# Prefix products taken by contraction block with both token halves, squares on ScalarE in a ring of four, the running sum on VectorE, own tokens behind both sums

## Chip, cores and metric

The kernel runs on all 8 cores of one Trainium2 chip. Each core runs the same program on its own 128 tokens and one sample token; no core waits for another. The time is device microseconds of the slowest core. Engines are called PE (TensorE), DVE (VectorE), ACT (ScalarE), POOL (GpSimd) and SP (SyncE, which here only issues transfers).

## What is computed

One layer of a hybrid decoder, in float32, with D_MODEL 1024, 1024 prompt tokens and 8 sample tokens:

```python
h = rmsnorm(x, g_mix)
z = h @ w_in                                   # 1024 x 2048
q, k, v, lru_x, lru_g, sc_b, sc_c, sc_u = jnp.split(z, cuts, axis=-1)
a_out = attn_prompt(q, k, v, sinks)            # window of 128 keys
xc, _ = causal_conv(lru_buf, lru_x, lru_conv_w)
hseq, h_last = rglru(xc + lru_conv_b, h0, ...) # recurrence over all tokens before
b_out = hseq * gelu(lru_g)
c_out = sc_b * causal_conv(sc_buf, sc_c * sc_u, sc_conv_w)
x = x + concat(rmsnorm(a_out), rmsnorm(b_out), rmsnorm(c_out)) @ w_out
up = rmsnorm(x, g_ffn) @ w_up                  # 1024 x 5632
x = x + (silu(conv3(g)) * conv3(u)) @ w_down   # then a final rmsnorm
```

with `rmsnorm(x, g) = x * rsqrt(mean(x * x) + eps) * g`. Only `lru_x`, 256 of the 2048 columns of `w_in`, is needed for the tokens ahead of a core's own, because the recurrence runs over them.

## The kernel before

Features lie on the 128 partitions (`KD` = 8 contraction blocks), tokens in the free dimension. Each core has `xp`, the `PRE` = 892 tokens ahead of its own, and `xl`, `LOC` = 134 columns of own tokens, halo and sample. The work goes in stages: the prefix stage (`lru_x` for 892 tokens and for the own ones), the mix stage (projections `Z_JOBS`, gates, attention, convolutions), the output projection, the up projection with its convolution, the down projection and the final norm. Every engine has its own program, written out by hand in order, and they meet through semaphores.

The change is in the prefix stage. The matmuls there keep float32's accuracy with three one-pass products: weights and activations are split into a rounded high part (`lxw_hi`, `xp_hi`, by ACT) and the rest (`lxw_lo`, `xp_lo`, by DVE), and PE sums high x high, high x low, low x high. The 892 tokens are two halves `t` of `PT` = 446 columns, since a bank of PSUM holds 512. Before, everything goes by half: `XP_PIECES` loads half 0 of all blocks and then half 1; `xp_high(t, k)` and `xp_low(t, k)` split one block of one half; `lx_jobs(t, ks)` multiplies (6 matmuls a block) into banks 2t and 2t + 1.

The norm of the prefix tokens is applied to the products afterwards (`lx_evac`, `kv_evac`), so it needs the sum of squares over 1024 features. For half 0 POOL squares each piece as it lands and DVE adds up the eight blocks (`sq_tree(0)`); for half 1 ACT squares all at once (3568 columns) and DVE adds again (`sq_tree(1)`). `sum_p(t)` on PE adds over the partitions, and ACT makes the inverse root (`rstd`). The own tokens are normed before their products: ACT squares `xl` into `sq_l`, POOL adds its blocks up, PE sums, ACT makes `rstd_l`, DVE makes `hl` in eight instructions. POOL also makes `hk`, the last `KPRE` = 126 prefix tokens times the gain, for the products of `k` and `v`.

After the prefix products PE multiplies `hl` with the two units of `lru_x` weights (`blocks`, 2 x 8 matmuls in plain float32, each two records in the trace), with `sum_p(1)` between the units, and goes on to `z_job`, `gates` and so on in the order `MIX_ORDER`. Weights of all stages come as 512 KB units through 15 slots; units 2 to 6 go into free early slots at once, and from unit 7 on they go into slots that lie over `xp_hi` and `xp_lo`, so they wait:

```python
elif u == EARLY_SLOTS:
    sp.wait_ge(lx_done, 2 * LX)
```

`lx_done` is 4 when the last prefix matmuls are done, and 6 when the own tokens' are.

## Time and profile before

| | |
|---|---|
| runs | 233.19, 233.21, 239.31 us; median 233.21 |
| profiled execution | 232.52 us |
| its span on core 7, the slowest | 230.7 us (cores 227.9 to 230.7) |
| busy on core 7 | PE 203.3 us (88%), DVE 187.9 (81%), ACT 154.1 (67%), POOL 54.8 (24%) |
| read from HBM | 52.13 MB, 230 GB/s over the span |

The span goes from the first to the last instruction of a core; the execution's own time lies around it. A busy PE is not PE at its peak: a matmul is counted busy at either clock, and its end overlaps the next. Line numbers are those of the kernel before. `region_a` is the memory that holds `xp` and the squares in this stage and later tiles afterwards; `early_slots` and `late_slots` are the weight slots.

### The profile page before, as it was taken

The page shows a single profiled execution, that of the slowest core. Times are in us where ns is not written, and L with a number is a line of the kernel's source. Part 1 is how long each engine was busy: PE and PEld are TensorE (multiplying, and loading weights), DVE is VectorE, ACT ScalarE, POOL GpSimd, SP SyncE. Part 2 cuts the span into 40 slices and gives each one's busy share as a digit, 9 for nine tenths or more (in the row PEclk, how much of TensorE's full clock was granted, in tenths as well). Part 3 has the DMA queues.
Part 4 walks back from the last instruction along what each step waited for, and adds up shares of the span by engine and source line. Part 5 has one row for each costly group of instructions (what it writes and reads, how often), then busy time and mean ns, then how long its engine had stood idle before and what let it go on. Part 6 is the DMA issues. An engine that isn't in the chain of part 4 may idle for free.

```text
span 230.7 us, 4616 instructions; the slowest of 8 cores (227.9 to 230.7 us)
## 1 busy us (share of the span) xinstructions
PE 203.3 (88%) x1700; PEld 185.4 (80%) x1700; DVE 187.9 (81%) x369; ACT 154.1 (67%) x328; POOL 54.8 (24%) x93
## 2 busy tenths in 40 slices
PE   0497879999999799899799999999999897999990
PEld 0296659996587789799688999999999896899990
DVE  0599999397099798899679999799998999999612
ACT  2486380806889992657479788969888795978001
POOL 2384760000004000000001121212211230059941
PEclk9999999999999999999999999999999999798886
DMA  5999940899944525517899999999999992295002
GB/s 101 258 333 297 339 169 0 269 285 322 382 122 173 182 95 179 183 36 194 202 347 317 342 330 342 346 300 298 327 339 334 332 333 117 59 333 208 0 0 92
DMA packets 18181, 53.19 MB, mean 231 GB/s; under 512 B 3024, under 2 KB 5840, under 8 KB 18160
## 3 DMA queue, kind: packets, MB, share of 16 engines
q1 hardware_dynamic: 17872, 52.70, 70.9%
q8 instruction: 13, 0.21, 0.4%
q10 hardware_dynamic: 288, 0.20, 0.3%
q14 instruction: 8, 0.07, 0.2%
HBM read 52.13 MB, written 0.90 MB: 230 GB/s over the span
## 4 chain that ended last, share of the span: by engine, by line
DVE 44%; PE 31%; ACT 15%; DMA 4%; issue 3%; SPq 1%; DVEq 0%; ACTq 0%
DVE late_slots_low L1060 10%; PE psum L1193 9%; PE psum L1451 8%; DVE early_slots_low L1060 8%; ACT highs L690 5%; PE psum L1456 4%; DMA region_a<-in_xp 4%; DVE xp_lo L840 4%; DVE region_a L1119 3%; DVE region_a L1126 3%; DVE psum L1110 3%; PE psum L1257 2%; PE psum L1206 2%; DVE lxw_lo L836 2%; DVE hl L873 2%
## 5 line engine op out<-in xcount | busy, mean ns | idle before, releaser
L1429 PE MATMUL psum<-h_high_low,highs 128*128 128x264 f32 x248 | 37.8, 295 | 1.7 <-DVE region_a L1126 0.7
L1060 DVE TENSOR_TENSOR late_slots_low<-late_slots,highs 128x1024 bf16<-128x1024 f32 (+1 forms) x32 | 38.7, 1217 | 0.0
L690 ACT ACTIVATE highs<-late_slots 128x1024 fp32r<-128x1024 f32 (+1 forms) x32 | 33.1, 1046 | 1.9 <-DMA late_slots<-in_w_down 1.9
L1429 PEld LDWEIGHTS psum<-h_high_low,highs 128*128 128x128 f32 x248 | 32.0, 189 | 2.3 <-issue 1.4
L1060 DVE TENSOR_TENSOR early_slots_low<-early_slots,highs 128x1024 bf16<-128x1024 f32 (+1 forms) x28 | 32.8, 1199 | 0.0
L1451 PE MATMUL psum<-y_high_low,highs 128*128 128x260 f32 x176 | 30.1, 314 | 2.0 <-DVE y_high_low L1150 2.0
L690 ACT ACTIVATE highs<-early_slots 128x1024 fp32r<-128x1024 f32 (+1 forms) x28 | 28.2, 1037 | 0.6 <-PE psum L1400 0.5
L1451 PEld LDWEIGHTS psum<-y_high_low,highs 128*128 128x128 f32 x176 | 25.2, 212 | 2.4 <-DVE y_high_low L1150 2.4
L500 POOL TENSOR_TENSOR region_a<-region_a 128x129 f32<-128x129 f32 x20 | 8.6, 428 | 75.6 <-ACT region_a L788 75.6
L1206 PE MATMUL psum<-xp_hi,lxw_hi 128*128 128x446 f32 x32 | 11.1, 427 | 9.2 <-ACT xp_hi L547 7.6
L1193 PE MATMUL psum<-hl,late_slots 128*128 128x134 f32 x128 | 16.3, 279 | 0.0
L1193 PEld LDWEIGHTS psum<-hl,early_slots 128*128 128x128 f32 x128 | 15.4, 189 | 0.9 <-issue 0.7
L1193 PE MATMUL psum<-hl,early_slots 128*128 128x134 f32 x128 | 15.9, 278 | 0.0
L1193 PEld LDWEIGHTS psum<-hl,late_slots 128*128 128x128 f32 x128 | 15.2, 189 | 0.8 <-issue 0.8
L1206 PEld LDWEIGHTS psum<-xp_hi,lxw_hi 128*128 128x128 f32 x32 | 6.7, 212 | 10.4 <-issue 7.9
L784 ACT ACTIVATE region_a<-psum,const 128x128 f32<-128x128 f32 x44 | 14.1, 388 | 0.0
L1119 DVE SCALAR_TENSOR_TENSOR region_a<-psum,const,region_a 128x128 f32<-128x128 f32 x44 | 13.2, 341 | 0.6 <-ACT region_a L784 0.6
L1206 PE MATMUL psum<-xp_lo,lxw_hi 128*128 128x446 f32 x32 | 10.4, 411 | 3.3 <-DVE xp_lo L840 3.2
L1126 DVE SCALAR_TENSOR_TENSOR region_a<-psum,const,region_a 128x129 f32<-128x129 f32 x44 | 13.2, 341 | 0.0
L840 DVE SCALAR_TENSOR_TENSOR xp_lo<-region_a,const,xp_hi 128x446 fp32r<-128x446 f32 x16 | 12.0, 801 | 1.0 <-ACT xp_hi L547 1.0
L836 DVE TENSOR_TENSOR lxw_lo<-early_slots,lxw_hi 128x512 fp32r<-128x512 f32 x4 | 6.3, 1599 | 7.9 <-ACT lxw_hi L541 7.9
L547 ACT ACTIVATE xp_hi<-region_a,const 128x446 fp32r<-128x446 f32 x16 | 9.8, 659 | 4.1 <-DMA region_a<-in_xp 4.1
(217 smaller groups left out, 440.1 us busy)
## 6 DMA issues: line engine op xcount, KB each, us to landing
early_slots<-in_w SPq DMA_DIRECT2D x33, 512.0 KB, 9.0
late_slots<-in_w SPq DMA_DIRECT2D x33, 512.0 KB, 8.5
late_slots<-in_w_down SPq DMA_DIRECT2D x9, 448.0 KB, 7.6
early_slots<-in_w_down SPq DMA_DIRECT2D x7, 448.0 KB, 7.3
region_a<-in_xp SPq DMA_DIRECT2D x7, 446.0 KB, 11.5
late_slots<-in_w_down SPq DMA_DIRECT2D x6, 512.0 KB, 7.8
early_slots<-in_w SPq DMA_DIRECT2D x4, 256.0 KB, 8.4
early_slots<-in_w_down SPq DMA_DIRECT2D x2, 512.0 KB, 6.6
```

The source lines that it names most:

```text
L547: nc.scalar.activation(xp_hi[:, k, half(t)], xp[:, k, half(t)], ACT.Copy, scale=gain_mix[:, k:k + 1]).then_inc(xp_hi_ready, 1)
L690: nc.scalar.activation(high(u), slot(u)[:, 0:unit_len(u)], ACT.Copy).then_inc(high_ready, 1)
L784: nc.scalar.activation(taps[:, j, 0:OWN], bank[j % UP_BANKS][:, 0:OWN], ACT.Copy, scale=ffn_cw[:, j, 0:1]).then_inc(up_begun, 1)
L836: V.tensor_tensor(lxw_lo[:, u, cols], slot(u)[:, cols], lxw_hi[:, u, cols].bitcast(F32), ALU.subtract).then_inc(lxw_lo_ready, 1)
L840: V.scalar_tensor_tensor(out=xp_lo[:, k, half(t)], in0=xp[:, k, half(t)], scalar=gain_mix[:, k:k + 1], in1=xp_hi[:, k, half(t)].bitcast(F3 ...
L1060: V.tensor_tensor(low(u), slot(u)[:, 0:unit_len(u)], high(u).bitcast(F32), ALU.subtract).then_inc(low_ready, 1)
L1119: V.scalar_tensor_tensor(out=t[:, 0:OWN], in0=x[:, 1:1 + OWN], scalar=ffn_cw[:, j, 1:2], in1=t[:, 0:OWN], op0=ALU.mult, op1=ALU.add).then_ ...
L1126: V.scalar_tensor_tensor(out=t[:, 0:OWN + 1], in0=x[:, 2:3 + OWN], scalar=ffn_cw[:, j, 2:3], in1=t[:, 0:OWN + 1], op0=ALU.mult, op1=ALU.ad ...
L1193: ins = mm(out, slot(u)[:, k * P:(k + 1) * P], x(k), start=(k == 0), stop=(k == n - 1))
L1206: ins = mm(bank[LX * t + u][:, 0:PT], a[:, u, w], b[:, k, half(t)], start=(k == i == 0), stop=(k == KD - 1 and i == 2))
L1429: mm(ps[:, 0:2 * SW], high(u)[:, k * P:(k + 1) * P], h2_hl[:, k, :, :].rearrange("p h t -> p (h t)"), start=(k == 0), stop=False)
L1451: mm(ps[:, 0:2 * YW], high(u)[:, (k - lo) * P:(k - lo + 1) * P], y_hl[:, k, :, :].rearrange("p h t -> p (h t)"), start=(k == 0), stop=False)
```

## The change

The prefix stage goes by contraction block. A block is loaded, rounded and split with all 892 tokens in one instruction (block 0 still in halves), and PE runs its 12 matmuls with each operand pair over both halves. ACT squares every block into a ring of four (`SQ_RING`, in place of eight blocks of 446); DVE adds each to a running sum in `rstd_p` as it comes (`sq_add`). DVE also takes over POOL's tree of `sq_l` (`sq_l_tree`) and `hk`. Both `sum_p` come behind the last prefix product, and the own tokens behind both. ACT makes `rstd_l` behind its last square. PE runs ten matmuls of `ones` and `ident` (`WARM`) into bank 7 while it waits for the first block.

```diff
-XP_PIECES = ((0, 0, 1), (0, 1, 2), (0, 2, 4), (0, 4, 6), (0, 6, 8), (1, 0, 2), (1, 2, 4), (1, 4, 6), (1, 6, 8))
+XP_PIECES = ((0, 1, 0, PT), (0, 1, PT, PRE), (1, 2, 0, PRE), (2, 3, 0, PRE), (3, 4, 0, PRE), (4, 6, 0, PRE), (6, 8, 0, PRE))
+SQ_RING = 4
+WARM = 10
...
             load_lx(0, 0)
             load_xp(0)
             load_lx(1, 0)
-            load_xp(1)
-            load_xp(2)
+            for i in range(1, 5):
+                load_xp(i)
             load_lx(0, 1)
             load_lx(1, 1)
-            load_xp(3)
-            load_xp(4)
             load_xp(5)
             sp.dma_start(xl[:, :, :], dram["xl"]).then_inc(xl_landed, 16)
-            for i in range(6, len(XP_PIECES)):
-                load_xp(i)
+            load_xp(6)
             sp.dma_start(const[:, KD:], dram["const"][:, KD:]).then_inc(const_landed, 16)
...
-            for i in range(5):
-                pool.wait_ge(xp_landed[i], 16)
-                k = slice(*XP_PIECES[i][1:])
-                nc.gpsimd.tensor_tensor(sq_p[:, k, :], xp[:, k, half(0)], xp[:, k, half(0)], ALU.mult).then_inc(sq_p_ready, 1)
-            pool.wait_ge(sq_l_ready, 1)
-            for i, n in enumerate((4, 2, 1)):
-                if i:
-                    pool.wait_ge(sq_l_added, i)
-                nc.gpsimd.tensor_tensor(sq_l[:, 0:n, :], sq_l[:, 0:n, :], sq_l[:, n:2 * n, :], ALU.add).then_inc(sq_l_added, 1)
...
-            nc.gpsimd.tensor_tensor(hk[:, :, :], xp[:, :, PRE - KPRE:], gain_mix.unsqueeze(2).broadcast_to([P, KD, KPRE]), ALU.mult).then_inc(hk_ready, 1)
...
+            def xp_square(k):
+
+                if k >= SQ_RING:
+                    act.wait_ge(sq_p_added, max(k - SQ_RING, 1))
+                nc.scalar.activation(sq_p[:, k % SQ_RING, :], xp[:, k, :], ACT.Square).then_inc(sq_p_ready, 1)
...
             xp_high(0, 0)
             lxw_high(1, 0)
-            for k in range(1, 4):
-                xp_high(0, k)
+            xp_high(0, 1)
+            xp_square(0)
+            xp_high(1)
+            xp_high(2)
+            xp_square(1)
+            xp_high(3)
+            xp_square(2)
             for u in range(LX):
                 lxw_high(u, 1)
-            for k in range(4, KD):
-                xp_high(0, k)
-            for k in range(2):
-                xp_high(1, k)
+            xp_square(3)
+            xp_high(4)
+            xp_square(4)
+            xp_high(5)
             act.wait_ge(xl_landed, 16)
             nc.scalar.activation(sq_l[:, :, :], xl[:, :, :], ACT.Square).then_inc(sq_l_ready, 1)
-            for k in range(2, KD // 2):
-                xp_high(1, k)
+            xp_square(5)
+            xp_high(6)
+            xp_high(7)
+            xp_square(6)
+            xp_square(7)
             act.wait_ge(consts_made, 2)
             act.wait_ge(sum_l_done, 1)
             rstd(rstd_l[:, :], bank[7][:, 0:LOC], D, rstd_l_ready)
-            for k in range(KD // 2, KD):
-                xp_high(1, k)
-            act.wait_ge(sq_p_added, 1)
-            nc.scalar.activation(sq_p, xp[:, :, half(1)], ACT.Square).then_inc(sq_p_ready, 1)
...
+            def sq_add(k):
+
+                dve.wait_ge(sq_p_ready, k + 1)
+                if k > 1:
+                    dve.wait_ge(sq_p_added, k - 1)
+                V.tensor_tensor(rstd_p[:, :], sq_p[:, 0, :] if k == 1 else rstd_p[:, :], sq_p[:, k % SQ_RING, :], ALU.add).then_inc(sq_p_added, 1)
+
+            def sq_l_tree():
+                dve.wait_ge(sq_l_ready, 1)
+                link(V.tensor_tensor(sq_l[:, 0:4, :], sq_l[:, 0:4, :], sq_l[:, 4:8, :], ALU.add))
+                link(V.tensor_tensor(sq_l[:, 0:2, :], sq_l[:, 0:2, :], sq_l[:, 2:4, :], ALU.add))
+                V.tensor_tensor(sq_l[:, 0, :], sq_l[:, 0, :], sq_l[:, 1, :], ALU.add).then_inc(sq_l_added, 1)
...
             pe.wait_ge(consts_made, 3)
-            lx_jobs(0, range(KD))
-            lx_jobs(1, range(0, 1))
-            pe.wait_ge(sq_l_added, 3)
+            for i in range(WARM):
+                mm(bank[7][:, 0:P], ones[:, :], ident[:, :], start=True, stop=True)
+            lx_job(0, (0,))
+            lx_job(0, (1,))
+            for k in range(1, 6):
+                lx_job(k)
+            pe.wait_ge(sq_l_added, 1)
             mm(bank[7][:, 0:LOC], ones[:, :], sq_l[:, 0, :], start=True, stop=True).then_inc(sum_l_done, 1)
-            lx_jobs(1, range(1, 3))
+            for k in range(6, KD):
+                lx_job(k)
             sum_p(0)
-            lx_jobs(1, range(3, KD))
+            sum_p(1)
             pe.wait_ge(hl_ready, 1)
             for u in range(LX):
-                if u == 1:
-                    sum_p(1)
                 blocks(bank[4 + u][:, 0:LOC], u, lambda k: hl[:, k, :]).then_inc(lx_done, 1)
```

The order of DVE's instructions before, from the second halves of the weights to the end of the square sums of half 1 (`region_a` are the squares there, `x2` or more is a run of equal instructions):

```order
L836 TENSOR_TENSOR lxw_lo<-early_slots,lxw_hi 128x512 x2
L840 SCALAR_TENSOR_TENSOR xp_lo<-region_a,const,xp_hi 128x446 x6
L848 TENSOR_TENSOR region_a<-region_a 128x1784
L848 TENSOR_TENSOR region_a<-region_a 128x892
L849 TENSOR_TENSOR rstd_p<-region_a 128x446
L840 SCALAR_TENSOR_TENSOR xp_lo<-region_a,const,xp_hi 128x446 x2
L873 SCALAR_TENSOR_TENSOR hl<-xl,const,rstd_l 128x134 x8
L840 SCALAR_TENSOR_TENSOR xp_lo<-region_a,const,xp_hi 128x446 x4
L854 SCALAR_TENSOR_TENSOR small<-const 128x2
L848 TENSOR_TENSOR region_a<-region_a 128x1784
L848 TENSOR_TENSOR region_a<-region_a 128x892
L849 TENSOR_TENSOR rstd_p<-region_a 128x446
```

And now, over the same stretch (`sq_add` writes `rstd_p`; the last row is the product that POOL made):

```order
L833 TENSOR_TENSOR lxw_lo<-early_slots,lxw_hi 128x512 x2
L838 SCALAR_TENSOR_TENSOR xp_lo<-region_a,const,xp_hi 128x892
L846 TENSOR_TENSOR rstd_p<-rstd_p,region_a 128x892
L838 SCALAR_TENSOR_TENSOR xp_lo<-region_a,const,xp_hi 128x892
L850 TENSOR_TENSOR sq_l<-sq_l 128x536
L851 TENSOR_TENSOR sq_l<-sq_l 128x268
L852 TENSOR_TENSOR sq_l<-sq_l 128x134
L846 TENSOR_TENSOR rstd_p<-rstd_p,region_a 128x892
L838 SCALAR_TENSOR_TENSOR xp_lo<-region_a,const,xp_hi 128x892 x2
L846 TENSOR_TENSOR rstd_p<-rstd_p,region_a 128x892 x3
L882 SCALAR_TENSOR_TENSOR hl<-xl,const,rstd_l 128x134 x8
L885 TENSOR_TENSOR hk<-region_a,const 128x1008
```

The low halves are half as many with twice the columns, the additions stand between them one block at a time, POOL's tree and `hk` are in the row, and `hl` stands behind the last addition instead of in the middle of the low halves.

The order of PE's matmuls before, around the own tokens' sum and the first `sum_p`:

```order
L1220 MATMUL psum<-sq_l,ones 128x134
L1206 MATMUL psum<-xp_hi,lxw_hi 128x446 x2
L1206 MATMUL psum<-xp_lo,lxw_hi 128x446 x2
L1206 MATMUL psum<-xp_hi,lxw_lo 128x446 x2
L1206 MATMUL psum<-xp_hi,lxw_hi 128x446 x2
L1206 MATMUL psum<-xp_lo,lxw_hi 128x446 x2
L1206 MATMUL psum<-xp_hi,lxw_lo 128x446 x2
L1214 MATMUL psum<-rstd_p,ones 128x446
L1206 MATMUL psum<-xp_hi,lxw_hi 128x446 x2
```

And now, from the own tokens' sum over the last two blocks to the own tokens and the first projection:

```order
L1232 MATMUL psum<-sq_l,ones 128x134
L1214 MATMUL psum<-xp_hi,lxw_hi 128x446 x4
L1214 MATMUL psum<-xp_lo,lxw_hi 128x446 x4
L1214 MATMUL psum<-xp_hi,lxw_lo 128x446 x4
L1214 MATMUL psum<-xp_hi,lxw_hi 128x446 x4
L1214 MATMUL psum<-xp_lo,lxw_hi 128x446 x4
L1214 MATMUL psum<-xp_hi,lxw_lo 128x446 x4
L1222 MATMUL psum<-rstd_p,ones 128x446 x2
L1200 MATMUL psum<-hl,early_slots 128x134 x16
L1200 MATMUL psum<-hk,early_slots 128x126 x8
```

Each operand pair has four matmuls in a row (two weight units, two halves) instead of two, both `sum_p` (`rstd_p`, `ones`) stand behind the last prefix product, and nothing lies between the two units of the own tokens.

## Rows read from the trace of the kernel before

**Rows 1.** Chain of waits, core 7, 0 to 70 us: start us, us, what
```profile
12.36 2.10 DVE xp_lo L840 x2
14.46 4.16 DVE lxw_lo L836 x2
18.62 4.65 DVE xp_lo L840 x6
...
28.84 3.98 DVE hl L873 x8
...
33.47 4.72 PE psum L1206 x22
...
40.77 10.91 PE psum L1193 x96
```

**Rows 2.** PE timeline, core 7: start us, us, engine, line, what [idle before]
```profile
13.40 0.95 PE L1206 MATMUL psum<-xp_hi,lxw_lo 128*128 128x446 f32 x2
...
24.24 0.57 PE L1206 MATMUL psum<-xp_lo,lxw_hi 128*128 128x446 f32 x2
...
26.10 0.50 PE L1220 MATMUL psum<-sq_l,ones 128*128 128x134 f32 x2 [0.89 <-POOL sq_l L453]
...
39.86 0.91 PE L1214 MATMUL psum<-rstd_p,ones 128*128 128x446 f32 x2
...
42.44 1.94 PE L1193 MATMUL psum<-hk,early_slots 128*128 128x126 f32 x16
```

**Rows 3.** DVE timeline, core 7, same columns
```profile
6.42 0.69 DVE L836 TENSOR_TENSOR lxw_lo<-early_slots,lxw_hi 128x512 fp32r<-128x512 f32 x1 [6.42 <-ACT lxw_hi L541]
...
14.38 4.24 DVE L836 TENSOR_TENSOR lxw_lo<-early_slots,lxw_hi 128x512 fp32r<-128x512 f32 x2
...
27.57 1.27 DVE L840 SCALAR_TENSOR_TENSOR xp_lo<-region_a,const,xp_hi 128x446 fp32r<-128x446 f32 x2
...
32.74 2.45 DVE L840 SCALAR_TENSOR_TENSOR xp_lo<-region_a,const,xp_hi 128x446 fp32r<-128x446 f32 x4
...
35.19 3.12 DVE L848 TENSOR_TENSOR region_a<-region_a 128x1784 f32<-128x1784 f32 x2
...
49.31 1.29 DVE L911 SCALAR_TENSOR_TENSOR region_a<-x_pad,const,region_a 128x1028 f32<-128x1028 f32 x1
```

**Rows 4.** POOL timeline, core 7, same columns
```profile
14.18 3.89 POOL L448 TENSOR_TENSOR region_a<-region_a 128x892 f32<-128x892 f32 x2 [0.80 <-DMA region_a<-in_xp]
...
27.14 0.56 POOL L457 COPY x_pad<-const 128x3 f32<-128x3 f32 x1 [1.09 <-DMA const<-in_const]
...
29.42 1.96 POOL L462 TENSOR_TENSOR hk<-region_a,const 128x1008 f32<-128x1008 f32 x1
```

**Rows 5.** Line 873, core 7: ns min/median/max of one, first and last start
```profile
L873 DVE SCALAR_TENSOR_TENSOR hl<-xl,const,rstd_l x8: 347/377/1978, 28.8 to 32.5; 128x134 f32<-128x134 f32 x8
```

**Rows 6.** ACT timeline, core 7, columns as in rows 2
```profile
18.32 1.23 ACT L547 ACTIVATE xp_hi<-region_a,const 128x446 fp32r<-128x446 f32 x2 [1.02 <-DMA region_a<-in_xp]
20.18 1.10 ACT L564 ACTIVATE sq_l<-xl 128x1072 f32<-128x1072 f32 x1 [0.63 <-DMA xl<-in_xl]
...
29.55 3.17 ACT L573 ACTIVATE region_a<-region_a 128x3568 f32<-128x3568 f32 x1
```

**Rows 7.** Core 7, stretch: us, PE busy (records), granted clock, DMA share, GB/s
```profile
195.00:200.00 5.00, 3.95 (x23) 0.66 0.02 3
```

**Rows 8.** Core 5, the same stretch and columns
```profile
195.00:200.00 5.00, 4.34 (x45) 1.00 0.43 128
```

**Rows 9.** Cores: span and mean granted clock
```profile
core 5: 227.9 us, clock 0.979
...
core 7: 230.7 us, clock 0.967
```

**Rows 10.** PE timeline, core 5, first matmul on hk
```profile
41.64 1.94 PE L1193 MATMUL psum<-hk,early_slots 128*128 128x126 f32 x16
```

**Rows 11.** Core 2, columns as in rows 7
```profile
20.00:30.00 10.00, 6.92 (x27) 0.79 1.01 327
```

More of the change, by code:

```diff
@@ L875, in _ @@
             ins.then_inc(hl_ready, 1)
-            for k in range(KD // 2, KD):
-                xp_low(1, k)
+            V.tensor_tensor(hk[:, :, :], xp[:, :, PRE - KPRE:], gain_mix.unsqueeze(2).broadcast_to([P, KD, KPRE]), ALU.mult).then_inc(hk_ready, 1)
             dve.wait_ge(const_landed, 16)
```

80 lines of the change are left out of this document (39 added, 41 removed).

## Prediction

> **What bounds the kernel now.** I read the chain of waits first, since it says which engine ends last in the stretch that the change touches, and then the timelines of DVE, ACT, POOL and PE over the first 50 us of core 7, the slowest. The chain to 42.4 us is one row of DVE work between a transfer and PE: two low halves of activations in 2.10 us, two low halves of weights in 4.16 us, six more low halves in 4.65 us, a tree of square sums, then the eight `hl` products in 3.98 us; one more low half behind them lets PE in, with the last eleven pairs of prefix matmuls, 4.72 us, and its own tokens [rows 1]. From there on PE works through the projections without a break (96 matmul records in 10.91 us) [rows 1]. Its first matmul on `hk`, the first of the projections `k` and `v`, starts at 42.44 us [rows 2]. I call this time T. Everything from T on is the same program before and after, so the question is how much earlier T comes, and whether what follows moves with it.
>
> Why DVE is slow is seen where POOL works beside it. A low half of weights (512 columns) takes 0.69 us at 6.4 us and 4.24 us for two at 14.4 us [rows 3], where POOL squares two pieces in 3.89 us [rows 4]. Two low halves of activations (446 columns) go in 1.27 us at 27.6 us [rows 3]: there the transfers still run (the constants landed only at 27.14 us and five weight units follow them in the queue) and POOL does only tiny copies [rows 4]. So it is POOL, not the transfers. The same holds for the `hl` products: their median is 377 ns and one of them took 1978 ns [rows 5], beside POOL's `hk` product of 1.96 us [rows 4].
>
> That is a place for a rule. The Trainium skill, "SBUF — State Buffer", "Who interferes with whom", says that GpSimd and a VectorE instruction with two SBUF inputs take turns on one pair of ports, each holding it for its whole instruction. By that rule all the slowness goes with POOL's work, and the DVE sum below stays at 11.0 us; if it belonged to the transfers, its nine long instructions would cost 9.6 x 4.65 / (6 x 0.60) = 12.4 us instead of 9.6, and T would be 2.8 us later.
>
> **What a piece costs.** ACT: 1072 columns take 1.10 us and 3568 take 3.17 us [rows 6], so 0.83 ns a column, and 892 columns take 0.95 us. DVE: 446 columns every 0.60 us (four in 2.45 us), 1028 columns in 1.29 us, of which the next instruction overlaps 0.08 us, so 1.21 us [rows 3]; between them 1.05 ns a column, and 892 columns cost 1.07 us. A check: the tree's steps of 1784 and 892 columns took 3.12 us together [rows 3], and these prices give 2.01 + 1.07 = 3.08. PE: two prefix matmuls of 446 columns take 0.57 us at 24.2 us, of which the next pair overlaps 0.17, so one pair in 0.40 us; at 13.4 us, at half the pace, 0.95 us with 0.20 of overlap, 0.75 us [rows 2]. A contraction block has 12 matmuls, thus 2.4 us, or 4.5 us at the lower clock. `sum_p` is two records and occupies PE 0.75 us of its 0.91 [rows 2].
>
> **The change part by part.**
> 1. *Loads.* The queue now brings whole contraction blocks. The order is the same up to the third block; the piece with blocks 4 and 5 is complete when 3700 KB are through (256 + 223 + 256 + 223 + 3 x 446 + 512 + 892). Before, ACT was released at 3254 KB at 18.32 us and at 3790 KB (own tokens `xl`) at 20.18 us [rows 6]. By bytes the piece lands at 19.9 us. The last piece (5128 KB) lies between 3790 KB and the constants at 5597 KB, 27.14 us [rows 4]: 25.3 us. Fewer and longer rows in a transfer: from no gain to one tenth of the 10 us between the first pieces and this one, I take none. The descriptors are fewer, so the queue costs nothing new.
> 2. *ACT.* It rounds with 892 columns instead of twice 446 and squares every block. Up to the third block this fits: rounding and squaring of blocks 0 to 3, and two weight halves, end at about 19.1 us, ahead of the piece at 19.9. Then block 4 is ready at 20.85 us, square 4 at 21.8, block 5 at 22.75, the own squares at 23.85, square 5 at 24.8, block 6 at 26.25, block 7 at 27.2, squares 6 and 7 at 28.15 and 29.1. None is later than DVE asks for it below, except block 6, by a few tenths at most. The cost is nothing on the path while DVE stays the slower; that margin is about 0.8 us at 19.1 us and 1.5 us at the end.
> 3. *DVE from block 4 on.* Four low halves and five additions of 892 columns, 9 x 1.07 = 9.6 us; the own-token tree (536, 268, 134 columns, with a wait after each of the first two), 1.4 us: 11.0 us. 20.85 + 11.0 = 31.85 us. Then `hl`: eight of 134 columns. The smallest 347 ns and the median 377 ns [rows 5], less 0.07 us of overlap as in the low halves, give 0.28 to 0.31 each: 2.2 to 2.5 us, I take 2.3; contended as before it would be 3.98. DVE is through with `hl` at 34.15 us. Before block 4 it waits for data and is free at about 19.8.
> 4. *PE.* Block 4 starts at 20.85 us, waits for its low half to 21.9, and ends at 23.5; block 5 at 25.9; the own sum, which waited 0.89 us for POOL [rows 2] and has its tree from DVE at 25.4, at 26.15; blocks 6 and 7 at 29.1 and 31.5. Then both `sum_p` after the last addition, 31.85 to 33.4 us. So DVE's `hl` at 34.15 is last by 0.75 us, and PE's own tokens follow: 2 x 1.83 = 3.7 us. T = 34.15 + 3.7 + 0.05 = **37.9 us**.
> 5. *POOL* keeps the state copies and three small products after 27.14 us; DVE may lose 0 to 0.3 us to them. `hk` moves to DVE behind `hl`: 1.2 us, and four evictions of 0.57 us, about 3.5 us, beside the 3.7 us of own tokens on PE, which needs bank 0 and `hk` only at T. If `hl` were early and this not hidden, it would cost at most 1 us.
> 6. *The ten matmuls ahead* run from about 1.7 to at most 6.2 us (10 x 0.46 us at the lower clock, twice the 0.23 us of an own-token matmul), while PE had nothing before 7.55 us. They cost nothing unless operands come before 6 us.
> 7. *Behind T.* The first convolution and PE's `k`, `v`, `q0` hang on T alone. Slots of the late region open at the last prefix matmul, 38.2 us before (33.47 + 4.72 [rows 1]), 31.5 now, so the weight stream moves 6.7 us forward, more than T. The rest shifts as a block.
>
> Sum: 42.44 - 37.9 = 4.5 us. The profiled execution took 232.52 us with a span of 230.7; 232.5 - 4.5 = 228.0. The median of the runs is 0.7 us above this execution, so **228.7 us**, -1.9%. A change of 2% (4.7 us) is about what this measurement tells from no change, and the forecast stands almost on it.
>
> **Rivals.** *B, more than the sum (226.0 to 227.9 us).* Longer rows bring the blocks up to 1 us sooner (ACT's margin allows 0.8), and the end of the kernel may lose a stretch at the lower clock: core 7 granted 0.66 between 195 and 200 us [rows 7], core 5 granted 1.00 [rows 8], and their spans are 230.7 and 227.9 us [rows 9]. With T at 42.44 [rows 2] and 41.64 us [rows 10], some 2 us hang on that stretch. But the slowest of eight cores counts, and the starts of the cores move closer together, so one will have it. *C, PE is the last after all (229.4 to 231.0 us).* In core 2 PE worked 6.92 of 10 us between 20 and 30 us and the granted clock was 0.79 there [rows 11]. A stretch at half clock of 4 us costs 2 us, of which the 0.75 us of margin hide some: +1.2 us; two such stretches +3. Missing ones with the small gaps of the new order are as likely as not. *D, the gain is given back (231.0 to 235 us):* the up projection is set by a stream that does not start earlier, or the convolution sets the gates. Against it: the last instruction of the first convolution, at 49.31 us [rows 3], was over a good 1 us before PE reached the gates at 51.7 [rows 1], and the slots open earlier than T moves.
>
> *E, slower.* The matmuls ahead end before 6.2 us and the first prefix ones wait on halves of transfers; if PE never gets to the full clock, blocks 4 to 7 cost 4 x 4.5 = 18 us from 20.85, the sums 3 and the own tokens 7.3 us: T = 49.2 us, the time 240 us. It loses more than it gains once PE is at the half clock for over 2 x (4.5 + 0.75) = 10.5 us of this stretch. Against it: before, with sparser starts, the pairs were at the full pace at 24.24 us [rows 2]. The Trainium skill, "TensorE: Matmul & The Clock Gate", Part 1, names the half rate as the default, which activity lifts; that is the ground on which E stands.
>
> That the change does not do what it says I give no chance: the orders show blocks of four matmuls and the tree on DVE.
>
> **Chances.** Forecast 0.50 (227.9 to 229.4), B 0.20, C 0.20, D 0.07, E 0.03. The range 226.0 to 231.0 holds the first three, about nine tenths, less what their ends miss. Faster by over 2% means under 228.5: B and half of the forecast's case, 0.45; within 2% 0.52; slower 0.03.
>
> **What would show it.** DVE's `hl` ends near 34 us with eight products in about 2.3 us; low halves of 892 columns 1.1 us, none of them stretched; ACT released for blocks 4 and 5 near 20 us; PE's first `hk` matmul near 38 us; late slots issued near 31.5. Wrong if the prefix matmuls run in pairs of 0.75 us behind 20 us, if squares on ACT make DVE wait, or if T moves and the end does not.

## The result: 237.56 us against 233.21, though the projections start 5.0 us earlier

The changed kernel took 237.56 us in the median of five runs (236.7 to 238.74), the kernel before 233.21 us beside it (233.1 to 239.31). The ratio is 1.0215, with an interval of 1.0174 to 1.0255. Ratios in this document rest on the executions counted as fast, here three of each kernel; in those three of the changed kernel two pairs of cores had a mean clock of 0.85 to 0.87, so this ratio compares a lowered clock with one that was not. The forecast was 228.7 us with a range up to 231.0, so it was wrong, and on the other side of no change. In three later groups of runs, on three chips, the same kernel was 1.9 to 2.2% shorter than the one before wherever no pair was low (below).

The profiled execution took 236.7 us. Two lines of the list of its cores: span, and mean granted TensorE clock.

```profile
core 3: 234.8 us, clock 0.862
...
core 7: 224.1 us, clock 0.970
```

The page is that of core 3, and its first part reads:

```profile
PE 221.9 (95%) x1720; PEld 203.6 (87%) x1720; DVE 181.7 (77%) x367; ACT 157.7 (67%) x328; POOL 42.4 (18%) x84
```

Six cores are between 224.1 and 228.2 us, two, 2 and 3, at 234.6 and 234.8. In all five executions cores 2 and 3 had a mean clock of about 0.86, and in three of them cores 6 and 7 too: not one execution of the changed kernel here kept all its cores at their clock. The kernel before had 227.9 and 230.7 us at 0.979 and 0.967 [rows 9]. Core 7, the core of the rows ahead of the prediction, is among the six that hold their clock, so the mechanism is read there, and the loss on core 3.

**Core 7, the chain of waits** (start us, us, what):

```profile
6.34 11.17 DMA region_a<-in_xp
17.53 1.05 ACT xp_hi L534
...
26.36 1.01 DVE rstd_p L846
...
27.46 1.14 DVE rstd_p L846
...
28.69 1.20 DVE rstd_p L846
29.89 2.30 DVE hl L882 x8
32.23 13.01 PE psum L1200 x112
```

It answers to [rows 1]. The 4.16 us for two low halves of weights and the 3.98 us for `hl` are gone; the low halves and the additions up to the last stand there at 1.0 to 1.2 us each, then `hl`, then PE at work without a break. **Core 7, DVE timeline** (start us, us, engine, line, what, [idle before]), which answers to [rows 3]:

```profile
16.58 1.28 DVE L833 TENSOR_TENSOR lxw_lo<-early_slots,lxw_hi 128x512 fp32r<-128x512 f32 x2
18.61 1.15 DVE L838 SCALAR_TENSOR_TENSOR xp_lo<-region_a,const,xp_hi 128x892 fp32r<-128x892 f32 x1 [0.75 <-ACT xp_hi L534]
...
26.27 3.62 DVE L846 TENSOR_TENSOR rstd_p<-rstd_p,region_a 128x892 f32<-128x892 f32 x3
29.81 2.37 DVE L882 SCALAR_TENSOR_TENSOR hl<-xl,const,rstd_l 128x134 f32<-128x134 f32 x8
```

Two low halves of weights take 1.28 us where two took 4.24 [rows 3]. The line of `hl` by itself (ns min/median/max, first and last start), against 347/377/1978 in [rows 5]:

```profile
L882 DVE SCALAR_TENSOR_TENSOR hl<-xl,const,rstd_l x8: 347/347/431, 29.8 to 31.8; 128x134 f32<-128x134 f32 x8
```

ACT, which the chain has at 17.53 us, was released there by the piece with blocks 4 and 5; that answers to [rows 6]. The piece with blocks 6 and 7 released it at 22.67 us.

**Core 7, PE timeline**, against [rows 2]:

```profile
1.69 4.64 PE L1226 MATMUL psum<-ident,ones 128*128 128x128 f32 x20 [1.69 <-POOL ident L435]
...
23.98 0.39 PE L1232 MATMUL psum<-sq_l,ones 128*128 128x134 f32 x2
...
29.95 1.77 PE L1222 MATMUL psum<-rstd_p,ones 128*128 128x446 f32 x4 [0.24 <-DVE rstd_p L846]
32.23 3.94 PE L1200 MATMUL psum<-hl,early_slots 128*128 128x134 f32 x32 [0.52 <-DVE hl L882]
36.01 1.94 PE L1200 MATMUL psum<-hk,early_slots 128*128 128x126 f32 x16
```

T, the start of the last line, is 36.01 us where it was 42.44 [rows 2]. Over the eight cores T is now 35.1 to 39.9 us, mean 36.9; before it was 40.1 to 43.3, mean 41.9. So the start of the projections moved 5.0 us forward in the mean and 3.4 us on the latest core, and the kernel became 4.4 us longer.

**Where the time went.** Stretches of core 3 (us; busy time of PE, PEld, DVE, ACT, POOL; granted clock; DMA share; GB/s):

```profile
30.00:40.00 10.00, 9.30 (x69) 8.05 (x69) 7.09 (x23) 6.37 (x9) 0.73 (x2) 1.00 0.84 255
40.00:50.00 10.00, 10.00 (x59) 8.22 (x59) 8.54 (x10) 1.78 (x4) 0.00 (x0) 0.81 0.99 313
...
190.00:200.00 10.00, 10.00 (x96) 9.72 (x95) 9.74 (x21) 8.04 (x21) 0.97 (x2) 0.81 0.95 272
200.00:210.00 10.00, 10.00 (x108) 9.64 (x107) 9.90 (x15) 6.53 (x8) 3.51 (x5) 0.99 0.52 145
```

and of core 7:

```profile
40.00:50.00 10.00, 9.89 (x66) 7.83 (x65) 8.29 (x11) 3.34 (x7) 0.00 (x0) 1.00 1.01 316
...
190.00:200.00 10.00, 9.83 (x88) 9.50 (x89) 9.93 (x14) 10.00 (x13) 1.84 (x2) 0.83 0.77 279
200.00:210.00 10.00, 10.00 (x101) 9.67 (x99) 9.90 (x14) 4.82 (x5) 9.77 (x10) 0.84 0.19 66
```

Both are at 1.00 up to 40 us. Then core 3 is granted 0.81 for 160 us and gets 1.00 back for the end; core 7 has 1.00 up to 190 us, a short dip, and 0.81 only from some 203 us to its end. The kernel before had that end too, on all eight cores (0.81 on each between 210 and 220 us); core 7 of before, same columns:

```profile
205.00:210.00 5.00, 5.00 (x50) 4.82 (x49) 4.93 (x9) 3.66 (x4) 4.82 (x5) 0.82 0.99 382
```

What 0.81 does to the records of the up projections, core 3 (ns min/median/max, first and last start):

```profile
L1440 PE MATMUL psum<-h_high_low,highs x248: 303/307/408, 118.2 to 192.4; 128*128 128x264 f32 x124
```

and core 7:

```profile
L1440 PE MATMUL psum<-h_high_low,highs x248: 279/284/392, 111.8 to 178.1; 128*128 128x264 f32 x124
```

The shortest and the median record are 8 to 9% longer (303 for 279 ns at the least). That is less than what the lower clock costs, since a record goes on while the next matmul has begun. The pace is read from starts. Core 3, PE timeline behind T:

```profile
42.21 4.58 PE L1200 MATMUL psum<-hl,early_slots 128*128 128x134 f32 x32
46.61 3.78 PE L1268 MATMUL psum<-region_a,gates_w 128*128 128x344 f32 x9
```

and core 7:

```profile
41.41 3.83 PE L1200 MATMUL psum<-hl,early_slots 128*128 128x134 f32 x32
45.08 4.28 PE L1268 MATMUL psum<-region_a,gates_w 128*128 128x344 f32 x12
```

Thirty-two matmuls take 4.40 us on core 3 (46.61 - 42.21) and 3.67 us on core 7, 20% more, near the 23% that 1/0.81 gives. Of the two levels, 1.2 and 2.4 GHz, 0.81 is neither. Over the whole stretch core 3 loses less than 20%, since PE of core 7 is not always at work in it (8.20 us of ten between 180 and 190 us, for one).

The account: T is 36.41 us on core 3 and 36.01 on core 7. The up projections start 6.4 us later, of which 6.0 were lost behind T; the last one starts 14.3 us later. From there to the end core 3 needs 42.4 us and core 7 46.0, as core 7 has its short dip and the 0.81 in that stretch, so 3.6 us come back and the spans differ by 10.7 us. The gain ahead of T was there, and a stretch of lower clock took more than twice the 4.5 us that were forecast.

### The profile page after: what moved, and what is told of

The parts are those of the page before. It is cut to its first block, busy times and chain, and to the rows that moved or that the text cites. A ratio compares the mean times of both kernels' runs of the same rounds, so it can differ in the third digit from the quotient of the medians.

```text
span 234.8 us, 4646 instructions; the slowest of 8 cores (224.1 to 234.8 us)
## 1 busy us (share of the span) xinstructions
PE 221.9 (95%) x1720; PEld 203.6 (87%) x1720; DVE 181.7 (77%) x367; ACT 157.7 (67%) x328; POOL 42.4 (18%) x84
## 4 chain that ended last, share of the span: by engine, by line
PE 79%; DVE 6%; DMA 5%; ACT 3%; SPq 2%; issue 2%; DVEq 0%
PE psum L1440 15%; PE psum L1200 15%; PE psum L1462 10%; PE psum L1448 10%; PE psum L1444 7%; DMA region_a<-in_xp 5%; PE psum L1467 5%; PE psum L1268 4%; PE psum L1411 3%; PE psum L1390 2%; PE psum L1379 2%; DVE rstd_p L846 2%; PE psum L1383 1%; PE psum L1350 1%; PE psum L1291 1%
## 5 line engine op out<-in xcount | busy, mean ns | idle before, releaser
L1440 PE MATMUL psum<-h_high_low,highs 128*128 128x264 f32 x248 | 41.9, 318 | 0.0
L1440 PEld LDWEIGHTS psum<-h_high_low,highs 128*128 128x128 f32 x248 | 36.2, 219 | 0.2 <-issue 0.2
L1200 PE MATMUL psum<-hl,late_slots 128*128 128x134 f32 x128 | 19.3, 314 | 0.0
L1200 PEld LDWEIGHTS psum<-hl,late_slots 128*128 128x128 f32 x128 | 18.2, 222 | 1.0 <-issue 0.9
L1200 PEld LDWEIGHTS psum<-hl,early_slots 128*128 128x128 f32 x128 | 17.1, 210 | 1.9 <-DVE hl L882 1.2
L620 ACT ACTIVATE region_a<-psum,const 128x344 f32<-128x344 f32 (+1 forms) x12 | 6.6, 546 | 11.4 <-PE psum L1268 11.4
L838 DVE SCALAR_TENSOR_TENSOR xp_lo<-region_a,const,xp_hi 128x892 fp32r<-128x892 f32 (+1 forms) x9 | 9.3, 1042 | 5.4 <-ACT xp_hi L534 5.3
L1117 DVE TENSOR_TENSOR psum<-psum,x_pad 128x132 f32<-128x132 f32 (+1 forms) x21 | 7.6, 364 | 5.9 <-ACT x_pad L770 5.8
L1448 PE MATMUL psum<-hl,late_slots 128*128 128x132 f32 x80 | 12.0, 313 | 0.0
L1448 PE MATMUL psum<-hl,early_slots 128*128 128x132 f32 x80 | 12.0, 313 | 0.0
L1444 PE MATMUL psum<-h_bf,early_slots_low 128*128 128x132 bf16 x128 | 11.6, 242 | 0.0
```

The lines of the kernel that those rows point to most:

```text
L1200: ins = mm(out, slot(u)[:, k * P:(k + 1) * P], x(k), start=(k == 0), stop=(k == n - 1))
L1440: mm(ps[:, 0:2 * SW], high(u)[:, k * P:(k + 1) * P], h2_hl[:, k, :, :].rearrange("p h t -> p (h t)"), start=(k == 0), stop=False)
L1444: ins = mm(ps[:, 0:SW], low(u)[:, k * P:(k + 1) * P], h2_bf[:, k, :], start=False, stop=(k == KD - 1))
L1448: ins = mm(ps[:, 0:SW], slot(u)[:, k * P:(k + 1) * P], h2[:, k, :], start=(k == 0), stop=(k == KD - 1))
```

## Experiments

Ratios are to the kernel before, run on the same chip beside them, with 95% intervals; no execution that they rest on has a low pair. "Low pair" means two cores of one pair (0 and 1, 2 and 3, ...) at a mean clock of 0.90 or less, rounded; the two cores of a pair always went down together. T and the lines shown are those of the one execution of each that was profiled. All line numbers of the changed kernel are those above.

### Group 1: does it come again, and from what

Here 9 of 11 executions of the kernel before had a low pair too, mostly at 0.89 to 0.90; the two without took 232.69 and 234.33 us, and the median of all was 239.97.

**The changed kernel unaltered.**

> The changed kernel as it is, beside the kernel before on the same chip. In its first profile six cores had a span of 224 to 228 us and cores 2 and 3 had 234.7 us at a mean granted clock of 0.86, 0.81 from 40 to 200 us. If the change brings this clock about, two or more cores have it in nearly all executions here too, and the time is 236 to 239 us. If it is chance or belongs to one chip, it is as rare here as in the kernel before, and the time is 226 to 229 us.

Measured: 234.26 us (228.74 to 238.76, six runs), ratio 0.9796 (0.9648 to 0.9943). The two executions without a low pair took 228.74 and 228.75 us. Those with one at 0.86 to 0.87 took 236.97 and 238.76, those with pairs at 0.90 alone 233.94 and 234.58. So the gain is there where no pair is low, and the loss goes with the clock. Whether the new order makes the low clock likelier is another question, taken up at the end of the next part.

**Without the ten matmuls ahead.** They are the one part of the change that only keeps PE busy.

```diff
-WARM = 10
+WARM = 0
```

> The changed kernel without the ten matmuls ahead of the first block. Theory 1 (PE's activity from 1.7 us on sets off the lower clock): no core at 0.86, the time 226 to 230 us. Theory 2 (the unbroken prefix products and own tokens from 10 to 45 us set it off): as the changed kernel, 236 to 239 us. Both: the first blocks' matmuls at the lower of the two levels until some time after 10 us, with T (the first matmul on hk) at most 1 us later.

Measured: 231.26 us (228.02 to 237.29), ratio 0.9795 (0.9691 to 0.9899). One execution still had a pair at 0.86, two a pair at 0.90. The ten matmuls are not needed for the low clock.

**The kernel before with the ten matmuls.**

```diff
+            for i in range(10):
+                mm(bank[7][:, 0:P], ones[:, :], ident[:, :], start=True, stop=True)
```

> The kernel before with only the ten matmuls ahead added. Theory 1: some cores at 0.86 in nearly all executions, 237 to 240 us. Theory 2: like the kernel before, 232 to 233.5 us in the undisturbed executions.

Measured: 239.88 us (231.79 to 242.89, eight runs), the median of the kernel before beside it (239.97); low pairs in seven of eight. In its profile cores 0 to 5 fall at the start of the up projections, not at T (core 0, columns as in the stretches above):

```profile
110.00:120.00 10.00, 8.39 (x70) 7.66 (x68) 7.60 (x18) 5.70 (x15) 0.00 (x0) 0.97 0.91 209
120.00:130.00 10.00, 10.00 (x93) 9.76 (x92) 9.02 (x20) 9.40 (x18) 1.08 (x2) 0.81 0.95 301
```

So the fall has at least two places: about 40 us (mean clock 0.86, some 10 us longer) and about 118 us (mean clock 0.89 to 0.90, some 5 to 9 us longer). Each place is read from one profile; for the other executions it is inferred from the mean clock.

**Weight stream held back.** The late slots' loads wait until the own tokens' products are done too (37.48 us instead of 29.73 on core 7; the kernel before issued them at 38.22), so that they do not run beside the own tokens.

```diff
-                    sp.wait_ge(lx_done, 2 * LX)
+                    sp.wait_ge(lx_done, 3 * LX)
```

> The changed kernel with the late slots' loads held until the own tokens' products are done (36 instead of 30 us), so that no transfer runs beside the own tokens, as before the change. Theory 3 (transfers beside PE at full clock set off the lower clock): no core at 0.86, 226 to 230 us. Theories 1 and 2: 236 to 239 us, unchanged.

Measured: 231.33 us (227.91 to 235.41), ratio 0.9768 (0.9685 to 0.9852). Three executions without a low pair at 227.91 to 228.3, three with pairs at 0.89 to 0.90, none at 0.86. T 35.1 to 39.1 us. The earlier stream is worth nothing to the time, and pairs fall to 0.89 without it.

### Group 2, a chip whose kernel before shows no low pair (median 230.88, 20 runs)

**Blocks 4 to 7 loaded one at a time**, for an earlier start of the DVE run behind block 4.

```diff
-XP_PIECES = (... (4, 6, 0, PRE), (6, 8, 0, PRE))
+XP_PIECES = (... (4, 5, 0, PRE), (5, 6, 0, PRE), (6, 7, 0, PRE), (7, 8, 0, PRE))
...
```

> The changed kernel with blocks 4 and 5, and 6 and 7, loaded one at a time. If the landing of the 892 KB piece gates DVE's second half (T comes 18.4 us after it on a fast and on a late core alike), block 4 lands about 1.4 us earlier (446 KB at 320 GB/s) and T is 1 to 1.4 us earlier on every core, the undisturbed time 0.5 to 1.5 us shorter than the changed kernel's 228.7. Rival: the transfers of a piece end together anyway, then no difference.

Measured: 225.26 us (225.06 to 225.62), ratio 0.976 (0.9737 to 0.9784), the lowest median here. T is 34.6 to 37.0 us, without the late cores of the changed kernel (39.9); but in group 3 the same version had 34.9 to 38.2.

**The same blocks as two transfers of token halves**, which brings back the short rows.

```diff
+                    for t in range(2):
+                        sp.dma_start(xp[:, lo:hi, half(t)], dram["xp"][:, lo:hi, half(t)]).then_inc(xp_landed[i], 16)
...
```

> The changed kernel with every piece from block 1 on loaded as two transfers of half the tokens, with rows of 1784 bytes as before the change. If the longer rows (3568 and 7136 bytes) brought blocks 4 and 5 forward, ACT is released for them 1 to 2.4 us later and T moves by as much. If the spread is that of the cores in a chip, T stays between 35 and 40.5 us.

Measured: 227.33 us (225.7 to 228.46), ratio 0.9844 (0.9809 to 0.9879). ACT starts on block 4 between 17.1 and 21.5 us, T is 35.5 to 39.9. The changed kernel has 16.8 to 21.4 and 35.1 to 39.9 in the first comparison, and T 35.0 to 39.6 on this chip (group 4), so row length does not explain why core 7 had its piece at 17.53 us.

**`hk` back on POOL**, behind `rstd_l` and the last addition, thus beside DVE's `hl`.

```diff
+            pool.wait_ge(rstd_l_ready, 1)
+            pool.wait_ge(sq_p_added, KD - 1)
+            nc.gpsimd.tensor_tensor(hk[:, :, :], xp[:, :, PRE - KPRE:], gain_mix.unsqueeze(2).broadcast_to([P, KD, KPRE]), ALU.mult).then_inc(hk_ready, 1)
...
```

> The changed kernel with the product hk back on POOL, begun when the own tokens' inverse root and the last addition are done, as before the change beside DVE's hl. By the theory that POOL and DVE exclude each other for two-input instructions, one or two of the eight hl products wait for it and DVE's 2.4 us for hl become 4 us, T 1.6 us later. Rival (the slow hl of before came from the transfers): hl stays at 2.4 us, T unchanged.

Measured: 230.05 us (228.02 to 246.35, nine runs), ratio 0.9933 (0.99 to 0.9967). DVE timeline of core 0:

```profile
32.69 4.09 DVE L888 SCALAR_TENSOR_TENSOR hl<-xl,const,rstd_l 128x134 f32<-128x134 f32 x8
```

its POOL:

```profile
32.95 1.87 POOL L454 TENSOR_TENSOR hk<-region_a,const 128x1008 f32<-128x1008 f32 x1 [2.27 <-DVE rstd_p L852]
```

and its PE:

```profile
36.84 5.58 PE L1205 MATMUL psum<-hl,early_slots 128*128 128x134 f32 x32 [2.24 <-DVE hl L888]
42.26 1.94 PE L1205 MATMUL psum<-hk,early_slots 128*128 128x126 f32 x16
```

PE of core 3, and a stretch of core 0 (columns as in the stretches above):

```profile
33.38 3.93 PE L1205 MATMUL psum<-hl,early_slots 128*128 128x134 f32 x32 [2.24 <-DVE hl L888]
```

```profile
38.00:40.00 2.00, 2.00 (x11) 2.00 (x11) 0.97 (x2) 0.69 (x1) 0.00 (x0) 0.50 0.97 301
```

POOL's one product of 1.87 us makes DVE's eight 4.09 us instead of 2.37 (4.08 or 4.09 on every core), and PE idles 2.24 us instead of 0.52. Behind that idle the own tokens take 5.58 instead of 3.94 us on core 0, where the granted clock is 0.50, the lower of the two levels. On five cores they take 5.58 to 5.60 us, on the other three 3.93 or 3.94 as before, after the same idle. From the start of block 4's rounding (20.50 us on core 0) to T it is 21.8 us instead of 18.4: 1.7 us for DVE and as much again for the clock. The unaltered kernel has 0.9807 on this chip (group 4), so 1.3 of its 1.9 points hang on the place of one POOL instruction, through both.

**PE made to wait ahead of its own tokens** until two evictions are through, a pause of some 2 us before the long run.

```diff
+            pe.wait_ge(lx_read, 2)
```

> The changed kernel with PE made to wait, ahead of the own tokens, for DVE's first two evictions, some 2 us. T is 2.1 us later and the undisturbed time 230.5 to 231 us. Theory 2 (the unbroken run of prefix products and own tokens lowers the clock at 40 us): no core with a mean granted clock of 0.85 to 0.87. If these appear as in the other variants, a pause of 2 us is not what decides.

Measured: 230.65 us (229.22 to 239.16, twelve runs), ratio 0.9974 (0.9945 to 1.0002). PE on core 0:

```profile
35.55 3.91 PE L1200 MATMUL psum<-hl,early_slots 128*128 128x134 f32 x32 [2.86 <-DVE x_pad L894]
```

and on core 5:

```profile
34.80 6.85 PE L1200 MATMUL psum<-hl,early_slots 128*128 128x134 f32 x32 [2.87 <-DVE x_pad L894]
```

T is 38.5 to 44.9 us, mean 41.0. After the same pause the own tokens take 3.90 or 3.91 us on three cores, 5.49 to 5.57 on three and 6.85 or 6.89 on two, so the edit costs its 2 us and, on five cores, a stretch at half pace. The time follows T back to the old value, which shows that what is gained or lost ahead of T reaches the end. One of twelve executions had the pair 0 and 1 at 0.86 (239.16 us): a pause of 2.9 us does not keep a pair from falling.

### Group 3, a third chip (before 232.0, 17 runs)

**One part alone: the kernel before, by halves as it was, with POOL's squares on ACT and its tree and `hk` on DVE.**

```diff
-                nc.gpsimd.tensor_tensor(sq_p[:, k, :], xp[:, k, half(0)], xp[:, k, half(0)], ALU.mult).then_inc(sq_p_ready, 1)
+            nc.scalar.activation(sq_p[:, 0:4, :], xp[:, 0:4, half(0)], ACT.Square).then_inc(sq_p_ready, 1)
+            nc.scalar.activation(sq_p[:, 4:8, :], xp[:, 4:8, half(0)], ACT.Square).then_inc(sq_p_ready, 1)
...
```

> The kernel before, by token halves and in its old order, with only POOL's part moved: ACT squares half 0 in two instructions, DVE has the own tokens' tree and hk. If POOL's work beside DVE was the cost, DVE's low halves run at 0.60 and 0.65 us and hl at 2.4 us: 1.8 + 2.8 + 1.0 + 1.6 us off the chain, less 1.4 for the tree and up to 1 for hk, T 3 to 5 us earlier than the 41 to 43 us of before and the time 1.5 to 2% shorter. If the order by blocks made the gain, T moves by less than 2 us and the time by less than 1%.

Measured: 231.77 us (231.16 to 244.49, fourteen runs), ratio 0.9982 (0.9952 to 1.0012). Of the two cases of the expectation the first did not come: DVE is as fast as foreseen (the line `hl` 2.24 us on core 0), but T is 41.5 to 45.0 us and the time unchanged. Why is not what its second case says (the order by blocks), or not that alone. The chain of core 0:

```profile
18.88 1.58 ACT region_a L548
...
21.58 1.60 ACT region_a L551
...
29.29 4.46 PE psum L1200 x12
...
34.69 6.05 PE psum L1200 x30
```

Its PE ahead of these products, and a stretch among them (columns as in the stretches above):

```profile
28.48 0.82 PE L1214 MATMUL psum<-sq_l,ones 128*128 128x134 f32 x2 [5.30 <-DVE sq_l L861]
```

```profile
30.00:32.00 2.00, 2.00 (x7) 1.79 (x6) 1.85 (x7) 2.00 (x5) 0.19 (x1) 0.50 0.90 319
```

ACT's two squares put 3.2 us between the roundings, and DVE sums the first half before it may do the own tokens' tree. So PE idles 5.30 us ahead of the own sum (3.90 to 5.61 over the eight cores; 0.89 on core 7 before [rows 2]), with half of the prefix products still behind it. Then the granted clock is 0.50, on core 0 until some 34 us: the first twelve of these products take 4.46 us, the next thirty 6.05. What POOL's leaving gives DVE is lost in this idle and in the slow clock behind it, and PE ends last. The run shows that this way of freeing DVE gives nothing. It does not show what a free DVE is worth in the old order, since no version without ACT's two squares in the row was run. In the new order the own sum stands at 23.98 us with no idle ahead of it and two blocks of products behind it. In four of the fourteen executions the pair 6 and 7 was at 0.86 (242.4 to 244.5 us), with the old order and T above 41 us in the profile: the fall of the clock is no property of the changed kernel alone.

**The changed kernel, the version with single blocks, and the one without the ten matmuls, again.**

> The changed kernel once more as the control of this call: undisturbed 2.0% under the kernel before. If the clock of 0.86 belongs to the changed kernel, it shows in some executions here and not in those of the kernel before; if to the chip, in both or in none.

> Blocks one at a time again, now beside the changed kernel itself: 1 to 1.5% under it, from an earlier release of DVE (T 34.5 to 37 us against 35 to 40.5). If cores that come to T together lower the clock at 40 us, it shows at least as often as in the changed kernel.

> Without the ten matmuls again, beside its control. Theory 1 (early PE activity brings the clock of 0.86): none here where the control has it. Else: as often as in the control. Undisturbed time the same as the changed kernel's within 0.5%, since DVE and not PE is last in the prefix stage.

Measured, six runs each and no low pair in any: 226.85 us, ratio 0.9778 (0.9738 to 0.9818), T 35.2 to 38.9; single blocks 226.2 us, 0.975 (0.9709 to 0.9791), T 34.9 to 38.2; without the ten matmuls 227.1 us, 0.9771 (0.9725 to 0.9818), T 34.9 to 36.9. The three intervals overlap. The ten matmuls are worth nothing to the time; single blocks are 0.3% better here, and 225.26 against 226.89 us on the chip of groups 2 and 4, in two different groups.

### Group 4, the chip of group 2 again: does the clock follow the numbers that are multiplied

I took the lowered clock just behind 190 us, which many cores show in every run, for a short form of the stretch at 0.81, and asked there. Three kernels with the same instructions: one unaltered, one with `hl` and `hk` multiplied by zero, one with the up projections' input zero as well.

```diff
-                ins = V.scalar_tensor_tensor(out=hl[:, k, :], in0=xl[:, k, :], scalar=gain_mix[:, k:k + 1], in1=rstd_l[:, :],
+                ins = V.scalar_tensor_tensor(out=hl[:, k, :], in0=xl[:, k, :], scalar=0.0, in1=rstd_l[:, :],
```

> The changed kernel unaltered, as the one to compare with in this group. If the granted clock holds as in the last two groups, 0.97 to 0.98 of the kernel before; if pairs of cores fall to 0.81 at 40 us as in the first comparison (mean clock 0.86), those executions are 10 to 11 us longer. Either way every core's clock should leave 1.00 for a while somewhere between 190 us and its end.

> The changed kernel with hl and hk multiplied by zero instead of by the gain, on the same engines: the instructions, waits and transfers are the same, but from T on (about 36 us) to the up projections (about 118 us) every z matmul multiplies zeros. The own tokens' x, q, k, v and the gates are then not those of the reference. Theory data (how much TensorE's arithmetic switches is what takes the clock down): no pair falls to 0.81 at 40 us in any execution, while the fall at 118 us can still occur, and the short 0.81 stretch behind 190 us stays. Theory activity (only which instructions run counts, not their numbers): pairs fall at 40 us as often as in the unaltered kernel beside it, and the median is within 0.5% of it. Where the unaltered kernel shows no low pair either, only the second half is told: the time stays within 0.5% by both.

> As the one before, and the up projections' input is zero too (the copy with the gain takes a scale of zero), so that up and down projections multiply zeros. Left out as well: the feed-forward part of the output. Theory data: granted clock 1.00 in every 10 us window up to the end on all cores, the short 0.81 stretch behind 190 us gone, mean clock 0.99 or more on each core, and the median 1.5 to 2.5 us under the unaltered kernel's. Theory activity: the 0.81 stretch behind 190 us stays on most cores, mean clocks 0.97 to 0.98 as before, and the median is within 0.5% of the unaltered kernel's.

Measured, six runs each: unaltered 226.89 us, ratio 0.9807 (0.9781 to 0.9833); zeros behind T 225.81 us, 0.9783 (0.9749 to 0.9817); zeros to the end 226.95 us, 0.9808 (0.9778 to 0.9839). The medians differ by 0.5% at most. The lowered clock is there in 5 cores of 8 in the unaltered kernel, in 3 with zeros behind T and in 6 with zeros to the end. But what it is was a surprise. Core 0 of the last kernel, stretches as above:

```profile
190.00:195.00 5.00, 4.43 (x30) 4.25 (x30) 5.00 (x7) 5.00 (x7) 0.00 (x0) 0.66 0.14 27
195.00:200.00 5.00, 5.00 (x57) 4.82 (x56) 4.93 (x9) 4.39 (x5) 1.45 (x2) 1.00 0.98 309
```

and its PE timeline:

```profile
189.23 0.51 PE L1462 MATMUL psum<-y_high_low,highs 128*128 128x260 f32 x2 [1.14 <-DVE y_high_low L1157]
190.57 0.58 PE L1462 MATMUL psum<-y_high_low,highs 128*128 128x260 f32 x2 [0.84 <-DVE y_high_low L1157]
...
191.69 1.87 PE L1462 MATMUL psum<-y_high_low,highs 128*128 128x260 f32 x7
...
196.97 1.09 PE L1462 MATMUL psum<-y_high_low,highs 128*128 128x260 f32 x7
```

PE idles 1.14 and 0.84 us among the first down projections, and then its matmuls are at half pace (seven in 1.87 us, 1.09 later) until about 195 us, the lower of the two levels. That is a dip after a pause, as in [rows 7], and neither the 0.81 of cores 2 and 3 nor the 0.81 that all cores of the kernel before had at their end in the first comparison: no core had such an end here or in the profiles of the changed kernel in groups 1 and 3. So the experiment answers another question than it was made for. The dip does not depend on the data. Whether the stretch at 0.81 does is not tested, since no low pair came in these 18 executions; what both theories say of the end of the kernel rests on a stretch that is not there.

## Why the prediction was wrong, by its steps

**The step that failed** is the seventh of the change, "The rest shifts as a block", and behind it the opening claim that from T on everything is the same. The program was the same; the clock that it was granted was not. On cores 2 and 3 the 160 us from 40 us ran at 0.81, and core 3 ended 10.7 us behind core 7, more than twice the gain that was forecast. The sum had no term for it. No rival had this place. Rival E looked for a lower clock ahead of T, where it did not come on core 7 (0.98 us for four prefix matmuls, 0.82 us apart, from 14.1 us on, and 1.00 between 30 and 40 us). The profile of before had shown all eight cores at 0.81 between 210 and 220 us, beside the short dip of [rows 7], and one of its three runs took 239.31 us. I read the dip, priced the end of the kernel with it in rival B, and left the 0.81 out of the sum; on the three chips of the later groups, where the changed kernel kept its forecast when no pair was low, no profile of it has this end.

**The mechanism ahead of T was right**, as all eight cores show. From the landing of blocks 4 and 5 to T the forecast had 37.9 - 19.9 = 18.0 us. Core 7 took 36.01 - 17.53 = 18.5; from the start of block 4's rounding all eight cores took 18.2 to 18.5. Term by term on core 7:

| term | forecast, us | measured, us |
|---|---|---|
| piece 4/5 landed, ACT starts on block 4 | 19.9 | 17.53 (16.8 to 21.4 over the cores) |
| block 4 rounded, behind the landing | 0.95 | 1.05 |
| nine DVE instructions and the tree | 11.0 | 11.2 (18.61 to 29.81) |
| eight `hl` | 2.3 | 2.37 |
| margin of `hl` behind both `sum_p` | 0.75 | 0.5 (`sum_p` over at 31.72) |
| own tokens on PE | 3.7 | 3.8 (32.23 to 36.01) |
| T | 37.9 | 36.01 (35.1 to 39.9) |

The mis-sized term is the landing. The count by bytes gave one number for eight cores that differ by 4.6 us. On core 4 the piece came late (ACT, then PE):

```profile
21.39 1.04 ACT L534 ACTIVATE xp_hi<-region_a,const 128x892 fp32r<-128x892 f32 x1 [2.30 <-DMA region_a<-in_xp]
```

```profile
39.85 1.95 PE L1200 MATMUL psum<-hk,early_slots 128*128 128x126 f32 x16
```

39.85 - 21.39 = 18.5 us again. The slowest core decides, and the spread ate what the earlier mean gave. That the gain on the slowest core came near 4.5 us is in part luck: core 7, for which the sum was made, gained 6.4 us in T and 6.6 us of span (230.7 to 224.1), and the latest core only 3.4 us in T. Where the clock held, the gain was 232.0 - 226.85 = 5.2 us, 231.15 - 226.89 = 4.3 and, from two and two executions, 4 to 6 us, around the 4.5 forecast.

**POOL as the cause of DVE's slowness** is shown from both sides: without POOL's product `hl` takes 2.24 to 2.37 us, with `hk` back on POOL 4.09 on core 0, where the transfers ran less (DMA share 0.57 between 32 and 34 us, against 0.90 on core 7 of the changed kernel between 30 and 32). The Trainium skill, "SBUF — State Buffer", "Who interferes with whom", has the two take turns on one pair of ports, each for a whole instruction; the longest `hl` product beside POOL, 1978 ns [rows 5], is about POOL's instruction of 1.96 us [rows 4], and the trace agrees. The additions were slower for another reason. The last three follow each other directly, and `sq_add` lets each wait for the one before it: on core 7 the second starts at 27.46 us and the third at 28.69 us, each 0.1 us behind the end of the one before, where the sum had let each overlap the next. With that the three take 3.62 us, against 3 x 1.07 = 3.2 in the sum. The last also takes 1.20 us where the first takes 1.08; what stretches it is not tested.

**The other steps.** ACT's squares delayed nothing: DVE waited 0.75 us at 18.61 for the transfer and did not wait for ACT again. The ten matmuls cost nothing (over at 6.33 us, 0.16 us ahead of the first product) and gave nothing (226.85 us with them, 227.1 without). The late slots' loads were issued from 29.73 us on core 7, where 31.5 was forecast, and coming earlier gave nothing. Rival D did not come: holding T back by a pause put the time back, so the gain ahead of T reaches the end. Rival C's half clock did not come: between 20 and 40 us the granted clock is 1.00 on all eight cores, where before it was under 1.00 on cores 1 to 4, among them the two latest (0.79 on core 2 [rows 11], T 43.3 us). Rival B's earlier transfers came on some cores; the longer rows are not the reason, as the halved rows show.

**What stays open** is what lowers the clock at 40 us. The executions with a pair at a mean of 0.87 or less: the changed kernel 5 of 5 in the first comparison and 2 of 18 later; without the ten matmuls 1 of 12; the kernel before 1 of 59 in the four groups (in the first comparison it took 239.01 and 239.31 us in two of five, with no clocks on record), and with the ten matmuls 2 of 8; the old order with POOL freed 4 of 14; `hk` on POOL 2 of 9, here with cores at a mean of 0.81, which must have been low for nearly the whole span; the pause 1 of 12; held-back loads 0 of 6, halved pieces 0 of 6, single blocks 0 of 12, zeros 0 of 12. How often it comes differs between the groups, and it takes both cores of a pair. None of the parts that were tried alone (the ten matmuls, the earlier weight stream, a run of PE without a pause, the early T) is needed for it. Whether the changed kernel is more liable to it than the one before is not settled: five of its seven cases are from one comparison on one chip. What two cores of a pair would share here, no run tells.

## What to carry to other kernels

A forecast for a kernel whose PE works 95% of the time carries the granted clock as a term of its own: read the clock of every core over the whole span of the profile before, and where a sustained 0.81 stands anywhere, set the price of meeting it earlier (here 160 us for 10 us) beside the gain. Compare cores that held their clock, since only they tell what an edit does. A GpSimd product beside a VectorE chain can cost that chain about its own length (1.7 us for a product of 1.87), and the idle that it brings to TensorE can cost as much again in clock. Moving such work away pays only where it does not make another engine wait: with the squares between ACT's roundings nothing was gained.
